# Taking away 68 of the 109 matmuls of zeros between the products of a streaming encoder step

## The diff under test

A function `pauses` decides for each tile product which of its 24 matmuls are followed by one of zeros. The first retention chunk has three in each of the tiles 0 to 2 and one in each of the tiles 3 to 6; the chunks R1, R2 and A1 have one in each of the tiles 0 to 3; all other tile products have none. In the U chunks only the first of the two banks has one.

```diff
-                        if paused and k == KT // 2:
+                        if paused and b == 0 and k == KT // 2:
                             pause(banks[:, b, 0:OWN_S])
...
+            def pauses(item):
+
+                if item[0:2] == ("R", 0):
+                    return (4, 12, 20) if item[2] < 3 else (12,) if item[2] < T_OWN else ()
+                return (12,) if item[2] < 4 and item[0:2] in (("R", 1), ("R", 2), ("A", 1)) else ()
...
-                    tile_product(c, t, n % 3, CW, paused=(4, 12, 20) if item[0:2] == ("R", 0) and t < T_OWN else () if item[0:2] == ("R", 0) else (12,)).then_inc(product, 1)
+                    tile_product(c, t, n % 3, CW, paused=pauses(item)).then_inc(product, 1)
```

## The computation

```
z  = rms_norm(x) @ w_in                 # 1024 -> 4168 columns: retention q k v g, attention q k v, indexer
y_r = group_norm(retention(q_r, k_r, v_r)) * silu(g)          # 4 heads of 128
idx = top_k(sum_h w_i relu(q_i . k_i))                       # 256 keys (136 for the sample) per query
y_a = attention(q_a, k_a[idx], v_a[idx])                     # 8 heads of 64
x  += [y_r, y_a] @ w_out
x  += relu(rms_norm(x) @ w_up)**2 @ w_down                    # 1024 -> 4096 -> 1024
y  = rms_norm(x)
```

## Where the time went without the edit

| what | value |
|---|---|
| median of 3 runs | 573.83 us (571.81 to 608.53) |
| the profiled execution's own time | 573.21 us |
| span of the slowest core in the profile | 571.4 us (cores: 564.6 to 571.4) |
| TensorE busy | 507.0 us, 89% |
| VectorE, ScalarE, GpSimd busy | 247.3, 215.3, 215.5 us |
| matmuls of zeros (L1271) recorded | 109 |
| mean granted TensorE clock, cores | 0.940 to 0.954 |

### One profiled run, no edit

One profiled execution on the slowest core, in us unless ns is written; L12 is line 12 of the kernel. 1 busy time (PEld: TensorE's weight loads), 2 busy tenths in 40 slices (PEclk: granted clock), 3 DMA queues, 4 the chain that ended last, 5 costly groups with the idle time before them and its releaser, 6 DMA issues.

```text
span 571.4 us, 10336 instructions; the slowest of 8 cores (564.6 to 571.4 us)
## 1 busy us (share of the span) xinstructions
PE 507.0 (89%) x3982; PEld 461.3 (81%) x3982; DVE 247.3 (43%) x590; ACT 215.3 (38%) x492; POOL 215.5 (38%) x362
## 2 busy tenths in 40 slices
PE   3547989799999599899889999999699999999994
PEld 2344967699989399699669979999588999999994
DVE  2374576999999515334433343125445111000002
ACT  3527567344342425534573574325333110100002
POOL 0452162897886763757625553223200000000000
PEclk9866988979999889999998999999688999999998
DMA  8967302202020230221240130071397999985000
GB/s 239 315 184 250 117 1 76 75 2 75 0 88 2 73 111 2 75 79 47 87 149 1 42 95 2 3 237 48 99 311 285 267 335 372 296 281 200 1 1 38
DMA packets 17392, 70.87 MB, mean 124 GB/s; under 512 B 3856, under 2 KB 6808, under 8 KB 10688
## 3 DMA queue, kind: packets, MB, share of 16 engines
q1 hardware_dynamic: 17344, 70.22, 37.9%
HBM read 68.44 MB, written 1.76 MB: 123 GB/s over the span
## 4 chain that ended last, share of the span: by engine, by line
PE 70%; POOL 8%; ACT 7%; DVE 6%; issue 4%; DMA 4%; SPq 1%; ACTq 0%; POOLq 0%; DVEq 0%
PE psum L1292 30%; PE psum L1281 21%; POOL w_split L1236 3%; PE psum L1313 3%; DMA idx_score<-in_xT_other 3%; PE psum L1366 3%; PE psum L1570 2%; PE psum L1471 2%; PE psum L1504 2%; ACT w_split L981 1%; PE psum L1415 1%; PE psum L1447 1%; DVE x_split L1741 1%; DVE w_split L1747 1%; DMA x_in_more<-in_xT_other 1%
## 5 line engine op out<-in xcount | busy, mean ns | idle before, releaser
L1292 PE MATMUL psum<-w_split,x_split 128*128 128x256 f32 x1344 | 183.2, 294 | 0.2
L1292 PEld LDWEIGHTS psum<-w_split,x_split 128*128 128x128 f32 x1344 | 172.7, 196 | 1.9 <-ACT att_qT L981 0.7
L1236 POOL TENSOR_TENSOR w_split<-w_raw,w_split 128x256 fp32r<-128x256 f32 x76 | 59.8, 820 | 30.9 <-ACT w_split L981 30.5
L981 ACT ACTIVATE z_tiles<-psum,rms 128x256 f32<-128x256 f32 (+1 forms) x64 | 30.3, 474 | 107.9 <-PE psum L1292 95.2
L805 POOL TENSOR_TENSOR rope_tmp<-z_tiles,sin 128x128 f32<-128x128 f32 (+1 forms) x64 | 31.0, 485 | 97.4 <-ACT z_tiles L981 96.2
L1281 PE MATMUL psum<-h,w_late 128*128 128x132 f32 x512 | 62.3, 283 | 0.0
L1281 PEld LDWEIGHTS psum<-h,w_late 128*128 128x128 f32 x512 | 61.1, 192 | 0.0
L1292 PE MATMUL psum<-w_split,own_split 128*128 128x256 f32 x336 | 48.0, 302 | 12.2 <-POOL w_split L1236 6.9
L1281 PE MATMUL psum<-u,w_late 128*128 128x132 f32 x512 | 57.8, 276 | 0.0
L1281 PEld LDWEIGHTS psum<-u,w_late 128*128 128x128 f32 x512 | 57.7, 190 | 0.0
L1292 PEld LDWEIGHTS psum<-w_split,own_split 128*128 128x128 f32 x336 | 45.0, 205 | 13.6 <-issue 13.6
(11 more groups left out here) (230 smaller groups left out, 765.5 us busy)
## 6 DMA issues: line engine op xcount, KB each, us to landing
w_late<-in_w_chunks SPq DMA_DIRECT2D x36, 1024.0 KB, 9.8
w_raw<-in_w_chunks SPq DMA_DIRECT2D x15, 1024.0 KB, 5.8
x_in_more<-in_xT_other SPq DMA_DIRECT2D x5, 512.0 KB, 10.4
heads_out<-in_x_other SPq DMA_DIRECT2D x4, 512.0 KB, 7.0
x_rows<-in_x_other SPq DMA_DIRECT2D x3, 512.0 KB, 7.4
w_raw_more<-in_w_chunks SPq DMA_DIRECT2D x1, 1024.0 KB, 14.7
idx_score<-in_xT_other SPq DMA_DIRECT2D x2, 512.0 KB, 11.5
z_tiles<-in_cache_kT SPq DMA_DIRECT2D x4, 256.0 KB, 2.7
```

The costliest lines, as they stand in the source:

```text
L981: return act.activation(out, in_, ACT.Copy, scale=scale)
L1236: ins = pool.tensor_tensor(lo, raw(c)[:, i, 0:w], hi.bitcast(F32), ALU.subtract)
L1292: ins = pe.matmul(ps[0:r, bank, 0:w], tile_split(t, a, k), halves[:, b, k, 0:w], start=q == 0, stop=q == len(passes) - 1)
```

## On the chip

Change in run time: -1.2%.

The kernel after takes 566.11 us (565.43 to 566.91), the kernel before 573.43 us; the ratio is 0.9878, 95% interval 0.9858 to 0.9899, so the change takes about 7.0 us away (573.43 x 0.0122).

What follows compares the result with a forecast made beforehand. The prediction took TensorE to set the pace where the change acts, with 70% of the chain that ended last. Up-projection 1.8 us plus tile products 4.0 us gave 5.8 us off about 573 us: 567.5 us, range 562.5 to 574.5.

Steps and rivals of the forecast that it cites:

- The price of one: On TensorE, in tile products and up-projection: each matmul of zeros costs a whole slot, 0.11 us.
- The up-projection, 1.8 us: In the up-projection: the 16 matmuls of zeros that leave all lie on the path, worth 1.8 us.
- The tile products: Retention and attention tiles: 52 zeros leaving are worth 5.7 us, 70% counted, 4.0 us; the rest ends in longer waits.
- The clock, "1 to 2 us either way": Shorter busy stretches can move a wait, so one more or fewer stretch of some 3.5 us falls to 0.50.
- The rival: Last two attention chunks and last retention chunk: granted clock falls without thin matmuls, 15 us more, 582.5 us; no separate chance.

## Review

### Why the prediction was right, and which step of it was not

The prediction was 567.5 us (562.5 to 574.5), 5.8 us less; measured were 566.1 us and a ratio of 0.9878 (0.9858 to 0.9899), about 7.0 us less. The main cause is the one it named: each matmul of zeros held a whole slot of TensorE of 0.11 us, and those that lay on the path gave it back, about 5.0 of the 7 us; the granted clock gave most of the other 2.

- **The price of one, 0.11 us: right.** A tile product with its turns of keys took 3.18 us with one matmul of zeros and takes 3.07 us without.
- **The up-projection, 1.8 us: right.** It went from 63.6 to 61.7 us for 16 fewer (medians of the cores). With these 16 alone taken away it took 61.6 us, and the mean span of a core fell by 1.2 us.
- **The tile products, 52 x 0.11 us x 70% = 4.0 us: wrong in its spread.** The share of TensorE in the chain over the whole span says nothing of one stage. The 20 zeros ahead of 197 us gave nearly nothing: the product near there started at 197.4 us before and at 197.6 after, and with these 20 alone away it started at 196.5, and the kernel took 0.9987 of the time (0.9965 to 1.0009). TensorE came sooner to a wait for ScalarE near 125 us, which grew from 1.0 to 2.3 us on the mean of the cores, and behind it the granted clock fell to 0.50 on most cores, where it had stayed at 1.00. The prediction had the lost part end in longer waits for GpSimd's splits and the attention; the stall at the split kept its 7 us. The 32 behind 197 us gave nearly all of their 3.5 us: about 0.1 us in each tile product, save for two whose 0.1 us went into a wait that follows. The early ones were counted too high and the late ones too low, and these two errors partly cancelled, which is luck: about 3.2 us in place of 4.0.
- **The clock, "1 to 2 us either way": right in size, and missed as a term.** It widened the range and stood in the sum at nothing, and most of the 2 us that the slots leave (3.2 + 1.8 = 5.0 of the 7) is the clock's. That the forecast of 5.8 us came within 1.2 us of the 7 is luck in part, as 0.8 us too much for the slots stood against the 2 left out for the clock. (573 - 5.8 is 567.2 us; its 567.5 is rounded up.) In the kernel before a stretch at 0.50 followed the stall near 300 us on 7 of 8 cores, after on 1 of 8; it costs 1.5 us where it lies (6.00 us for a piece of work that takes 4.50 without it). Part of that count is chance: with only the up-projection's zeros away, and nothing changed ahead of the stall, it was on 4 of 8. With only the 8 zeros of the two chunks ahead of it taken away, it was on none of the six cores traced at a mean clock above 0.93, and the mean span of a core fell by 2.5 us, where the slots are worth 0.7; with these 8 put back into the changed kernel it was on both such cores traced, and the mean span rose by 2.3 us. The stretch near 400 us shortened too: the stage from the last tile product to the up-projection, in which no zeros ever stood, fell from 39.3 to 38.5 us on the mean.
- **The rival, that the clock falls where the thin matmuls are missing: did not happen.** After the change products run back to back, and the granted clock there is 1.00 (2.4 GHz); with all 109 zeros away it was 1.00 too from 440 to 550 us on all eight cores of the execution traced. The mean clock of every core of the changed kernel was 0.94 or more in all four executions, so the change did not bring the fall. With all zeros away some cores had 0.91 or less in five of six executions, where the kernel before had such cores in 8 of 15; whether the 41 zeros that stay play a part in that is open. The Trainium skill (TensorE: Matmul & The Clock Gate, Part 1) tells of a peak-current limiter that takes a whole die to 13/16 once three of its cores run dense matmuls. In the traced execution of the changed kernel all eight cores ran the down-projection for 57.5 us at 1.00, so such a limit did not hold there, and the measurement decides.

What is not settled: the gains do not add up in the time. With the early, the late and the up-projection's zeros taken away one set at a time, the time fell by 0.7 and 3.2 us (ratios of 0.9987 and 0.9945), and for the third, which has no ratio, the mean core by 1.2 us: about 5.1 us together, where the whole change gives 7.0. In the mean span of a core the three give 0.5 + 5.2 + 1.2 = 6.9 us and the whole change 568.7 - 561.0 = 7.7, which is nearer. The time is that of the slowest of eight cores, and how far it lies above the mean core differs: 3.4 us before, 5.4 us with the late zeros alone away, 3.3 us after. Why the full change keeps the slowest core close was not isolated.

### What to carry to other kernels

A thin matmul is not a cheap one: here one of 4 columns, with a weight load of its own, held a slot of 0.11 us, much like its neighbours of 132 and 256 columns (what in it costs the slot was not isolated). Price a removal stage by stage, by which wait comes next in that stage, and not by an engine's share of the whole chain. When the work ahead of a stall moves by even 0.7 us, look at the granted clock behind the stall on all cores before you put the rest down to the removed work.

### What the runs showed of the hardware that was not expected

- Whether the clock falls behind a short stall depends on where the stall lies and not only on how long it is: a stall of 1.2 to 1.3 us near 300 us was followed by a stretch at 0.50 (1.2 GHz) on all cores on which it began 95.64 us or more after the end of the stretch near 200 us, and on none on which it began 95.49 us or less after it; of the two at 95.55 us one had it. Where it came, it began 98.99 us after that end on all 20 cores. The Trainium skill (TensorE: Matmul & The Clock Gate, Part 1) says that the gate falls to half rate when the engine has been idle; the traces agree in that each such stretch near 200, 300 and 400 us begins within or behind a stall, and near 300 us a stall of 1.2 us was enough.
- The fall is delayed. On core 0 before, the stall ends at 298.68 us, and the stretch runs from 300.3 to 303.7 us, over products that have no wait among them: it slows the work behind the stall, not the stall.
- A removal can bring such a stretch as well as take it away: near 125 us it was on none of the eight cores before and on five after, and over all kernels traced on none of the 30 cores with the early zeros and on 22 of the 26 without them (cores at a mean clock above 0.93).
